# PEER up rows of 128 tokens: summed by VectorE one rank at a time, with four output chunks accumulated in PSUM

## What was changed

In the up stage the fetched rows are taken by rank, as in the down stage: fetch `j` brings, for each of the 128 tokens, the up row of its `j`-th expert, and VectorE adds row times weight to `acc`, which lies in PSUM banks 5 and 6 (`sum_row`). The 128 ranks are spread over tiles 1 to 117. `rows_up`, its zero-padded stationary operand, the transposes of the weights and of the expert indices go. A fetch is released by `row_summed`, seven ranks back. The GELU of the fetched hidden values moves from tile 3 of the up stage to tile 122 of the down stage. Output chunks 0, 2, 4 and 6 accumulate in banks 0 to 3 over the whole up stage and are added to the residual once; chunks 1, 3, 5 and 7 go through banks 7 and 4 in turn and are added after every tile. TensorE still transposes the finished sum (into banks 5 and 6 now).

```diff
--- before.py
+++ after.py
@@ -88,6 +88,23 @@
     return False
 
 
+def leaves_bank(v):
+
+    return v % 2 == 1 or v >= PUP - DC
+
+
+def adds_to(v):
+
+    return sum(1 for m in range(v + 1) if leaves_bank(m))
+
+
+def up_bank(v):
+
+    k = v % DC
+    return (7, 4)[k // 2 % 2] if k % 2 else k // 2
+
+
+ADDS = adds_to(PUP - 1)
 LO_ON_DVE = [on_dve(n) for n in range(N_TILES)]
 LO_COUNT = [sum(1 for m in range(n + 1) if LO_ON_DVE[m] == LO_ON_DVE[n]) for n in range(N_TILES)]
 
...
@@ -898,14 +915,11 @@
         deep_f, index_f = side[:, 256:384], side[:, 384:512]
         gsum = side[:, 1408:1440].rearrange("p (t h) -> p t h", t=TT)
         experts_f = side[:, 1440:1568]
-        experts_t = side[:, 1440:1568].bitcast(U32)
         experts = side[:, 1568:1696].bitcast(U32)
-        w_t = side[:, 1568:1696]
         hid_g = side[:, 1696:1824]
         g_own = side[:, 1824:1952]
 
         columns_t = side[:, 0:3 * TD].rearrange("p (q t) -> p q t", q=3)
-        zeroed = side[:, 0:1088].rearrange("p (b z) -> p b z", b=2)
 
         oph_flat, opl_flat = (a.rearrange("p b c t -> p (b c t)") for a in (oph, opl))
         oh1 = oph_flat[:, 4096:6144].rearrange("p (b t i) -> p b t i", b=2, i=KEYS)
@@ -943,20 +957,15 @@
         UNIT_TILE = [UNIT_FROM + u * 5 // 6 for u in range(UNITS)]
         TURN_TILE = UNIT_FROM - 3
         ROUTE_DOTS, UNIT_DOTS, TAIL_DOTS = 60, 60, 8
-        QUADS = G // 4
         DENSE = (0, 1, 7)
-        QUAD_TILE = [13 + q * 32 // 10 for q in range(QUADS)]
-        W_TILE = 3
+        RANK_TILE = [1 + j * 117 // P for j in range(P)]
+        W_TILE = UNIT_TILE[-1] + TAIL_DOTS + 2
 
         def units_at(h):
             return [u for u in range(UNITS) if UNIT_TILE[u] == h]
 
-        def quads_at(v):
-            return [q for q in range(QUADS) if QUAD_TILE[q] == v]
-
-        def row_token(j):
-
-            return G // 4 * (j % 4) + j // 4
+        def ranks_at(v):
+            return [j for j in range(P) if RANK_TILE[j] == v]
 
         def dot_tile(k):
 
@@ -975,7 +984,7 @@
         GATHER_DOWN_AT = [17 + k // 2 if k < DOWN_RING else after_dot(k - DOWN_RING) for k in range(P)]
         UP_ORDER = [6] + [(P - DOWN_RING + i) % DOWN_RING for i in range(DOWN_RING)]
         GATHER_UP_AT = [PDOWN - 4] + [dot_tile(P - DOWN_RING + i) + 1 for i in range(DOWN_RING)]
-        GATHER_UP_AT += [PDOWN + QUAD_TILE[(j - UP_RING) // 4] + 1 + (j - UP_RING) % 4 // 2 for j in range(UP_RING, P)]
+        GATHER_UP_AT += [PDOWN + RANK_TILE[j - UP_RING] + 1 for j in range(UP_RING, P)]
         DOWN_COUNT = [-(-(P - b) // DOWN_RING) for b in range(DOWN_RING)]
         UP_COUNT = [-(-(P - b) // UP_RING) for b in range(UP_RING)]
 
@@ -1094,6 +1103,9 @@
                         evacuate(u - 1)
                 if h == UNIT_TILE[-1] + 1:
                     evacuate(UNITS - 1)
+                if h == W_TILE:
+                    act.wait_ge(s.dotted, was["dotted"] + P)
+                    act.activation(hid_g, hid_g, ACT.Gelu_apprx_tanh).then_inc(s.hid_g, 1)
                 act.wait_ge(tiles_done, n0 + PQ + h + 1)
                 if h >= 8 and h % 4 == 0:
                     act.wait_ge(s.hid_stored[h // 4 % 2], was["hid_stored"] + 16 * (h // 8))
@@ -1102,31 +1114,10 @@
                     for j in range(2 * (h - PDOWN + 4), 2 * (h - PDOWN + 4) + 2):
                         gated_hi(0, j)
 
-            def place_w(c):
-
-                if c < 2:
-                    act.wait_ge(s.w_copied, was["w_copied"] + 1)
-                else:
-                    act.wait_ge(s.quads, was["quads"] + 4 * (c - 1))
-                dst = zeroed[:, c % 2, 31:543].rearrange("p (g i r) -> p g i r", g=4, i=4)[:, :, :, 0]
-                act.copy(dst, w_t.rearrange("p (g m) -> p g m", g=4)[:, :, 4 * c:4 * c + 4]).then_inc(s.z_ready, 1)
-
             for v in range(PUP):
                 ahead_hi(act, n0 + PQ + PDOWN + v)
-                if v == W_TILE:
-                    act.wait_ge(s.dotted, was["dotted"] + P)
-                    act.activation(hid_g, hid_g, ACT.Gelu_apprx_tanh).then_inc(s.hid_g, 1)
-                if v == W_TILE + 4:
-                    act.wait_ge(s.w_turned, was["w_turned"] + 1)
-                    act.copy(w_t, ps[:, 4, 0:P]).then_inc(s.w_copied, 1)
-                    act.wait_ge(s.z_cleared, was["z_cleared"] + 1)
-                    place_w(0)
-                    place_w(1)
-                for c in range(2, QUADS // 4):
-                    if v == QUAD_TILE[4 * c] - 2:
-                        place_w(c)
-                if v == QUAD_TILE[-1] + 2:
-                    act.wait_ge(s.quads, was["quads"] + QUADS)
+                if v == RANK_TILE[-1] + 2:
+                    act.wait_ge(s.row_summed, was["row_summed"] + P)
                     act.copy(pair[:, :, :], acc).then_inc(s.acc_copied, 1)
                 if v // 8 + 1 < GROUPS:
                     gated_hi(v // 8 + 1, v % 8)
...
@@ -1155,16 +1146,14 @@
             def gather_up(j):
 
                 if j == 0:
-                    pool.wait_ge(s.turn_copied, was["turn_copied"] + 1)
                     for half in range(2):
                         pool.wait_ge(s.gate_stored[half], was["gate_stored"] + 16 * (GATE_BLOCKS // 2))
                 if 1 <= j < UP_RING:
                     pool.wait_ge(s.dotted, was["dotted"] + P - DOWN_RING + j)
                 if j >= UP_RING:
-                    pool.wait_ge(s.quads, was["quads"] + (j - UP_RING) // 4 + 1)
-                t = row_token(j)
+                    pool.wait_ge(s.row_summed, was["row_summed"] + j - UP_RING + 1)
                 pool.indirect_dma_start(ring[UP_ORDER[j % UP_RING]], None, up_rows[layer],
-                                        bass.IndirectOffsetOnAxis(ap=experts_t[:, t:t + 1], axis=0)).then_inc(up_gathered[j % UP_RING], 16)
+                                        bass.IndirectOffsetOnAxis(ap=experts[:, j:j + 1], axis=0)).then_inc(up_gathered[j % UP_RING], 16)
 
             for h in range(PDOWN + PUP):
                 ahead_lo(pool, n0 + PQ + h)
@@ -1235,8 +1224,8 @@
                     pe.wait_ge(s.routed, was["routed"] + 2)
                     for q, src in enumerate((e1, e2, g_all.rearrange("p t h k -> p t (h k)"))):
                         for tt in range(1, TT):
-                            pe.transpose(ps[:, 2 + q, (tt - 1) * P:tt * P], src[:, tt, :], ident)
-                    pe.transpose(ps[:, 4, TD:T], experts_f, ident).then_inc(s.turned, 1)
+                            last = pe.transpose(ps[:, 2 + q, (tt - 1) * P:tt * P], src[:, tt, :], ident)
+                    last.then_inc(s.turned, 1)
                 for u in units_at(h):
                     gates_of(u)
 
@@ -1244,39 +1233,17 @@
             pe.wait_ge(s.gelu_done, was["gelu_done"] + PDOWN)
             pe.wait_ge(s.gate_copied, was["gate_copied"] + 2 * UNITS)
 
-            def rows_up(q):
-
-                c, i = q // 4, q % 4
-                pe.wait_ge(s.z_ready, was["z_ready"] + c + 1)
-                for j in range(4 * q, 4 * q + 4):
-                    pe.wait_ge(up_gathered[j % UP_RING], 16 * (layer * UP_COUNT[j % UP_RING] + j // UP_RING + 1))
-                if q == 0:
-                    for d in range(2):
-                        pe.matmul(acc[:, d, :], zeroed[:, 1, 0:1].to_broadcast([P, P]), ring[6][:, d * 512:(d + 1) * 512],
-                                  start=True, stop=False, skip_group_check=True)
-                for d in range(2):
-                    for g in range(4):
-                        z0 = 32 * (4 * g + i) + 31 - q
-                        last = pe.matmul(acc[32 * g:32 * g + 32, d, :], zeroed[:, c % 2, z0:z0 + 32],
-                                         ring[UP_ORDER[(4 * q + g) % UP_RING]][:, d * 512:(d + 1) * 512],
-                                         start=False, stop=q == QUADS - 1, skip_group_check=True)
-                last.then_inc(s.quads, 1)
-
             for v in range(PUP):
-                if v >= 4:
-                    pe.wait_ge(s.added, was["added"] + v - 3)
                 g = v // 8
-                columns_step(pe, u0 + v, ps[:, v % 4, 0:TD], up_hi[g % 2], up_lo[g % 2],
+                if v % 2 == 1 and v > 4:
+                    pe.wait_ge(s.added, was["added"] + adds_to(v - 4))
+                columns_step(pe, u0 + v, ps[:, up_bank(v), 0:TD], up_hi[g % 2], up_lo[g % 2],
+                             start=v % 2 == 1 or g == 0, stop=v % 2 == 1 or g == GROUPS - 1,
                              ready=(lambda c, g=g: pe.wait_ge(s.gated_lo, was["gated_lo"] + 8 * g + c + 1)) if v % 8 == 0 else None)
-                if v == W_TILE + 3:
-                    pe.wait_ge(s.w_made, was["w_made"] + 1)
-                    pe.transpose(ps[:, 4, 0:P], hid_g, ident).then_inc(s.w_turned, 1)
-                for q in quads_at(v):
-                    rows_up(q)
-                if v == QUAD_TILE[-1] + 3:
+                if v == RANK_TILE[-1] + 3:
                     pe.wait_ge(s.acc_copied, was["acc_copied"] + 1)
```

(55 more changed lines are left out.)

## What the kernel has to compute

```python
def peer_layer(x, norm_g, w_query, sub_keys, expert_down, expert_up):
    hn = rms_norm(x, norm_g).reshape(b * s // 128, 128, d)
    def block(xb):
        # ... product-key search: expert indices idx (t, h, k), scores top
        g = jax.nn.softmax(top, axis=-1)
        hid = jax.nn.gelu(jnp.einsum('td,thkd->thk', xb, expert_down[idx]))
        return jnp.einsum('thk,thkd->td', g * hid, expert_up[idx])
    return x + lax.map(block, hn).reshape(b, s, d)
```

## The kernel as it stood

| | |
|---|---|
| time, median of 3 runs | 3308.33 us (3307.4 to 3309.71) |
| profiled execution, span | 3303.6 us |
| PE busy | 3242.8 us (98%), 18888 matmuls |
| DVE busy | 1739.7 us (53%) |
| ACT busy | 1392.5 us (42%) |
| POOL busy | 1866.1 us (56%) |
| DMA | 801.98 MB, mean 243 GB/s |
| chain that ended last | PE 82%, DVE 12%, issue 2%, POOL 1%, ACT 1%, DMA 1% |
| of it in `rows_up` (L1260) | 4% |

### One profiled run, no edit

The page is one execution under the profiler, slowest core; times in us unless marked ns, Lnnn a source line. Parts: engine busy times, 40 slices in busy tenths (PEclk is TensorE's granted clock), DMA queues, the critical chain, the costliest instruction groups (busy, mean ns, idle before and its releaser), DMA issues.

```text
span 3303.6 us, 48436 instructions
## 1 busy us (share of the span) xinstructions
PE 3242.8 (98%) x18888; PEld 2979.3 (90%) x18888; DVE 1739.7 (53%) x3840; ACT 1392.5 (42%) x2521; POOL 1866.1 (56%) x1079
## 2 busy tenths in 40 slices
PE   7998999999999999999999999999999999999999
PEld 6766899999999988888988878999999999888889
DVE  5254167996773444444432311789867634444443
ACT  4354233338884333333333332333488743333332
POOL 4323358986656355555354653689865564555552
PEclk9998999999999999999999999999999999999999
DMA  3211237888999688888532222489899987888883
GB/s 118 83 33 34 94 121 280 309 317 304 335 335 357 244 327 335 333 325 322 198 109 96 77 102 79 148 313 323 299 330 330 332 337 267 319 330 331 334 330 121
DMA packets 260227, 801.98 MB, mean 243 GB/s; under 512 B 23968, under 2 KB 73120, under 8 KB 259488
## 3 DMA queue, kind: packets, MB, share of 16 engines
q1 hardware_dynamic: 186272, 530.41, 44.5%
q0 software_dynamic: 73728, 268.47, 21.5%
HBM read 699.17 MB, written 99.61 MB: 242 GB/s over the span
## 4 chain that ended last, share of the span: by engine, by line
PE 82%; DVE 12%; issue 2%; POOL 1%; ACT 1%; DMA 1%; DVEq 0%; POOLq 0%; ACTq 0%
PE banks L254 21%; PE banks L256 21%; PE banks L255 21%; PE banks L1224 5%; PE banks L1260 4%; DVE arena L1304 2%; PE banks L269 1%; PE banks L270 1%; PE banks L271 1%; DVE arena L1379 1%; DVE gathered_rows L1304 1%; PE banks L1192 1%; PE banks L602 1%; DVE arena L1383 1%; DVE side L1321 1%
## 5 line engine op out<-in xcount | busy, mean ns | idle before, releaser
L221 POOL TENSOR_TENSOR weights_lo<-raw_ring,weights_hi 128x1024 fp32r<-128x1024 f32 x498 | 1247.9, 2507 | 1118.7 <-ACT weights_hi L215 1116.6
L254 PE MATMUL banks<-operand_hi,weights_hi 128*128 128x384 f32 (+1 forms) x4648 | 1604.0, 345 | 2.0 <-ACT arena L1100 1.2
L256 PE MATMUL banks<-operand_hi,weights_lo 128*128 128x384 f32 (+1 forms) x4648 | 1584.0, 341 | 0.0
L255 PE MATMUL banks<-operand_lo,weights_hi 128*128 128x384 f32 (+1 forms) x4648 | 1583.8, 341 | 0.0
L254 PEld LDWEIGHTS banks<-operand_hi,weights_hi 128*128 128x128 f32 x4648 | 872.9, 188 | 78.9 <-issue 54.3
L215 ACT CAST weights_hi<-raw_ring 128x1024 fp32r<-128x1024 f32 x624 | 653.4, 1047 | 641.2 <-PE banks L256 563.5
L255 PEld LDWEIGHTS banks<-operand_lo,weights_hi 128*128 128x128 f32 x4648 | 873.0, 188 | 21.4 <-issue 1.4
L256 PEld LDWEIGHTS banks<-operand_hi,weights_lo 128*128 128x128 f32 x4648 | 872.4, 188 | 21.7
L1462 DVE TENSOR_TENSOR residual<-residual,banks 128x384 f32<-128x384 f32 x256 | 141.9, 554 | 666.4 <-PE banks L256 666.4
L1100 ACT ACTIVATE arena<-banks 128x384 f32<-128x384 f32 x256 | 126.1, 493 | 540.3 <-PE banks L256 532.6
L1065 ACT CAST operand_hi<-arena 128x384 fp32r<-128x384 f32 x256 | 130.8, 514 | 267.7 <-DVE arena L1433 267.7
(11 more groups left out here) (210 smaller groups left out, 2902.3 us busy)
## 6 DMA issues: line engine op xcount, KB each, us to landing
raw_ring<-weight_tiles SPq DMA_DIRECT2D x624, 512.0 KB, 4.2
gate_scratch<-arena SPq DMA_DIRECT2D x24, 2048.0 KB, 14.4
arena<-gate_scratch SPq DMA_DIRECT2D x128, 384.0 KB, 7.6
hid_scratch<-arena SPq DMA_DIRECT2D x60, 768.0 KB, 7.3
arena<-hid_scratch SPq DMA_DIRECT2D x120, 384.0 KB, 5.9
arena<-up,side POOLq DMA_INDIRECT x146, 7.4
residual<-x_t SPq DMA_DIRECT2D x2, 1024.0 KB, 6.5
arena<-key_t SPq DMA_DIRECT2D x2, 1024.0 KB, 4.8
```

The lines of the kernel that those rows point to most:

```text
L221: eng.tensor_tensor(wl[:, b, :], raw[:, n % RING, :], wh[:, b, :].bitcast(F32), ALU.subtract).then_inc(done, 1)
L254: pe.matmul(out, w_hi, x_hi[:, c, :], start=start and c == 0, stop=False)
L255: pe.matmul(out, w_hi, x_lo[:, c, :], start=False, stop=False)
L256: last = pe.matmul(out, w_lo, x_hi[:, c, :], start=False, stop=stop and c == DC - 1)
```

## Timing with the edit

Run time went down by 3.5%.

The changed kernel takes 3192.4 us (median of 4 runs, 3185.42 to 3198.93) where the kernel before takes 3307.86 us: ratio 0.9647, 95% interval 0.9634 to 0.966, about 115 us faster. The forecast of 3178 us, 130 us faster, was 14 us too low; the range of 3164 to 3222 us holds the time. The four times lie in two groups, 3185.42 and 3186.67, 3198.14 and 3198.93 us; the profiled execution (span 3197.1 us) is one of the slower pair.

A forecast was written before the change was run, and what follows sets the result against it. The prediction took TensorE to bound the up stages: 3308 us less 135 us of TensorE work removed, plus 5 us for waits at group borders, gave 3178 us, with a range of 3164 to 3222 us.

The forecast's parts named there:

- What TensorE gets rid of: Up stages: TensorE drops 32 quads of fetched rows per layer, 2.05 us each, plus 1.7 us clearing; 135 us in all.
- VectorE keeps up, but narrowly: Up stages: the sums add 1.33 us per tile to VectorE, which still has about 0.9 us per tile left.
- The allowance of 5 us for waits at group borders: Up stages, group borders: VectorE's rest of the gated operand may come late, adding 5 us to the time.
- The DMA queues hold: Up stages: tiles shrink from 4.79 to 4.15 us, so DMA traffic rises from 328 to about 359 GB/s, expected to hold.
- The strongest way to slower: Both stages: VectorE, taking turns with GpSimd's splits, needs 5.0 us per tile, making splits late; about 3360 us; slower 0.05.
- The second half of the change: Up stages: half of VectorE's 0.55 us additions into the residual go away, saving 0.28 us per tile.

## Review

### Why the prediction was right, and what was mis-sized

**What TensorE gets rid of: right.** The forecast was 2.05 us for each four-token step and 1.7 us once per layer, 67.3 us a layer, all on the path that sets the end. With the new sums cut to 8 of 1024 columns, so that nothing on VectorE was in the way, the stretch from the last GELU to the end went from 605.0 to 537.2 us, 67.8 us less, and the kernel from 3309.1 to 3171.6 us. This is the main cause of the measured gain: 64 steps of four fetched rows, 1.85 us each plus 0.2 us in the first matmul behind, left an engine that is busy all the time, and nearly all of their work fits beside it on VectorE: with every sum done whole, the two up stages gave 121.7 of the 135.6 us.

**VectorE keeps up, but narrowly: right in direction, the margin was mis-sized.** The forecast left VectorE 0.9 us per tile. It added 1.05 us per tile to VectorE's work; in the window of 1400 to 1520 us VectorE's busy time went from 2.07 to 3.88 us per tile, 1.81 more. The missing part is the gate product, which went from 0.587 to 1.251 us (0.66 us per tile), and the sum itself, 1.28 for 1.22 us. The product reads two operands from SBUF. In the kernel before no product began while GpSimd was splitting a weight tile (1150 to 1600 us), and each took 0.55 us. In the changed kernel 58 of the 119 products between 1080 and 1600 us came up inside a split. Each of them ended 0.4 us after the split did (2.14 us for 0.55 in one case); the other 61 took 0.55 us. The sums, which read one operand from SBUF and one from PSUM, took 1.279 to 1.292 us each. VectorE's wait for TensorE ahead of the additions fell from 666.4 to 48.8 us, 0.2 us per tile and not 0.9. That operations get stretched is not due to the sums alone: in the kernel before with only half of the additions taken away, the low part went from 0.560 to 1.266 us, at no cost in time. The forecast named these turns with GpSimd under its way to slower and left them out of its margin. The Trainium skill's page "SBUF — State Buffer", section "SBUF: two separate sides", says that a VectorE operation with two SBUF inputs and a GpSimd operation that reads SBUF share one port pair, which the one that starts first holds for its whole length while the other is blocked. The trace agrees in the 2.14 us against 0.55 us.

**The allowance of 5 us for waits at group borders: the failed step, a term mis-sized.** The place was right: TensorE stalled in ten group starts for the low part of the gated operand, 10.1 us of idle time in all. Counted from the start of the matmul before to the start of the second one behind, less the usual 0.35 us, each stall cost 0.6 to 1.5 us, 12.8 us in all. The up stages gave 121.7 us instead of 2 x 67.8 = 135.6, so the term is 14 us and not 5. The stalls hang on the order of VectorE's list: with the sums moved between the product and the low part, and the same work to do, the stalls were gone and both up stretches fell to those of the kernel with cut sums (537.2 us for the last). Less work removes them too, as the cut sums show. The same move changes two things, the collision with GpSimd and VectorE's 89 us of waiting for ScalarE; their shares were not separated. That VectorE's free time is no number to subtract from was shown from the other side as well: one more addition of 0.55 us in every second tile (all eight chunks added after every tile, VectorE busy 96.9 of 100 us) cost nothing, 3187.8 against 3184.7 us, as the additions filled the wait for ScalarE.

**The DMA queues hold: right.** About 359 GB/s were forecast as needed. The changed kernel moved 350 with its stalls, and the two kernels without stalls 356 to 362 GB/s at a DMA share of 0.94 or 0.95, TensorE busy 100 of 100 us.

**What the forecast did not have: down stage 1.** Of the 14 us between forecast and median, 8 to 9 are the mis-sized term; the other 6 are that two of four runs were 12 us longer. In the profiled one of them down stage 1 took 634.3 us for 621, and TensorE waited 11.3 us for the result of the product-key search. Its rows show small operations of the search stretched beside GpSimd's split:

```profile
2283.81 2.40 POOL L238 TENSOR_TENSOR weights_lo<-raw_ring,weights_hi 128x1024 fp32r<-128x1024 f32 x1
2284.14 2.17 DVE L1332 TENSOR_SCALAR side<-side 128x128 uint32<-128x128 uint32 x1
...
2286.76 3.09 DVE L1336 CAST side<-side 128x128 f32<-128x128 uint32 x1
2287.33 2.42 POOL L238 TENSOR_TENSOR weights_lo<-raw_ring,weights_hi 128x1024 fp32r<-128x1024 f32 x1
```

The kernel before has the same thing in the same search; this cast is the one of 3.09 us above, once stretched and once not:

```profile
2195.49 2.40 POOL L221 TENSOR_TENSOR weights_lo<-raw_ring,weights_hi 128x1024 fp32r<-128x1024 f32 x1
2195.54 2.44 DVE L1369 CAST side<-side 128x128 f32<-128x128 uint32 x1
...
2341.15 0.22 DVE L1369 CAST side<-side 128x128 f32<-128x128 uint32 x1
```

What differs is how much of it there is. Operations of this search that took over 0.3 us more than the shortest of their kind lost 22.8 us in the kernel before, 32.8 us in the profiled execution of the changed kernel, and 25.1 us when it was run again. Between those two executions of the changed kernel that is 7.7 us, and their down stages differ by 8.0 us (634.3 and 626.3 us). The tie is a loose one, as with the sums cut to 8 columns 25.0 us were lost and the down stage took 620.8 us.

The search is the same code in both kernels. Run again, the changed kernel took 3183.0 to 3188.2 us, with the same up stages; so this is no steady cost of the sums on VectorE in the up stage. With the sums in their other place the long down stage came back (634.2 us, and times 16 us apart). What decides in which executions the two engines meet more often stays open. It may not be peculiar to the changed kernel: beside it the kernel before took 3307.19 to 3309.71 us, but in 20 later runs three were 12 to 15 us above the median (3321.82, 3323.62 and 3323.81 us). None of these three has a trace, so whether the search made them long is not shown.

**The strongest way to slower** (late splits in every tile, over 4.8 us per tile) did not come: tiles took 4.25 us in the middle of the up stage, and only 2.2 us of TensorE's waits in the profiled execution were for a split of GpSimd's.

**The second half of the change** (four chunks that stay in PSUM) was counted as 0.28 us per tile for VectorE. It brought nothing that can be measured: 3312.6 against 3309.1 us alone (interval of the ratio 0.9998 to 1.002), and undoing it in the changed kernel left the time at 3187.8 against 3184.7 us.

### What to carry to other kernels

Work taken off an engine that is busy without a break can come back in full, as long as the engine that takes it over has room at the right places; here 2 x 128 sums of 1.28 us on VectorE gave back 121.7 us in the up stages, and the whole 135.6 us in another order of the same work. To see whether there is room, do not subtract averages: put the new operation in its place in the engine's list, and ask which operations behind it now fall on another engine's long ones. In these kernels an operation that read one operand from PSUM was a good thing to lay beside GpSimd's splits and one with two SBUF operands was not, and a wait for another engine between two operations was the place for new work.

### What the runs showed of the hardware

- VectorE operations with two SBUF operands that came up during a split of GpSimd's ended 0.4 us after it, every one of the 58 products looked at in the changed kernel and the 49 low parts in the kernel before with fewer additions. A cast and a shift within SBUF were stretched too, to 2.44 and 2.17 us for 0.22. The sums, with one operand in PSUM, never were (254 in the trace, 1.279 to 1.292 us).
- The other way round, splits that began while such a product or low part ran took 2.61 us in the kernel before (48 of them), and those that did not, in the changed kernel, 2.38 to 2.41 us.
- A sum with one operand and the result in PSUM took 1.28 us for 128x1024, a dot product with one operand there and its result in SBUF 1.22 us.
- TensorE's granted clock fell while TensorE waited 11.3 us for the search (2312.8 to 2324.1 us). In the windows below (PE, PEld, DVE, ACT, POOL, clock, DMA share, GB/s) it goes from 1.00 (2305 to 2310 us), the 2.4 GHz level, to 0.50, the 1.2 GHz level, and is back at 1.00 after 2330 us. The first weight matmuls behind the wait began 0.32 us apart instead of 0.17. A wait of 2.6 us at the same place in the kernel before left it at 1.00.

```profile
2315.00:2320.00 5.00, 0.00 (x0) 0.00 (x0) 4.97 (x6) 0.00 (x0) 0.50 (x1) 0.50 0.95 307
2320.00:2325.00 5.00, 0.89 (x4) 0.90 (x5) 3.29 (x12) 3.59 (x5) 0.17 (x1) 0.50 0.12 49
2325.00:2330.00 5.00, 5.00 (x24) 5.00 (x23) 3.61 (x6) 1.07 (x2) 4.83 (x3) 0.66 0.35 113
2330.00:2340.00 10.00, 10.00 (x60) 9.92 (x59) 5.07 (x7) 5.73 (x15) 7.42 (x5) 1.00 0.75 256
```
